# Moving the high and low weight tiles of a two-layer decoder trunk to 320 modulo 1024 bytes in SBUF

**Profile.** One profiled execution on the slowest core, in us unless ns is written; L12 is line 12 of the kernel. 1 busy time (PEld: TensorE's weight loads), 2 busy tenths in 40 slices (PEclk: granted clock), 3 DMA queues, 4 the chain that ended last, 5 costly groups with the idle time before them and its releaser, 6 DMA issues.

```text
span 793.0 us, 17171 instructions
## 1 busy us (share of the span) xinstructions
PE 767.4 (97%) x6550; PEld 751.1 (95%) x6550; DVE 538.5 (68%) x983; ACT 462.4 (58%) x608; POOL 226.7 (29%) x190
## 2 busy tenths in 40 slices
PE   7999989999999999999999999999999999999995
PEld 7989889999999999999999999999899999999995
DVE  5776867887888546557646646655678888788442
ACT  6642657666565456358647737735856665655451
POOL 2520224333222532222222221201232234222331
PEclk9999999999999999999999999999999999999998
DMA  9653425665655555856586295475625756554721
GB/s 292 205 160 110 150 80 193 212 197 175 199 188 183 182 184 176 241 175 145 173 237 141 84 258 122 148 218 157 168 70 188 238 173 199 176 195 147 239 93 53
DMA packets 135613, 137.27 MB, mean 173 GB/s; under 512 B 3521, under 2 KB 134932, under 8 KB 135572
## 3 DMA queue, kind: packets, MB, share of 16 engines
q1 hardware_dynamic: 127808, 130.03, 50.4%
q10 hardware_dynamic: 7764, 6.67, 6.6%
HBM read 135.57 MB, written 1.12 MB: 172 GB/s over the span
## 4 chain that ended last, share of the span: by engine, by line
PE 53%; DVE 24%; issue 11%; ACT 7%; DMA 2%; DVEq 1%; ACTq 0%; POOL 0%; POOLq 0%
DVE wlo L845 9%; PE bank L1301 7%; PE bank L1303 6%; PE bank L1302 6%; PE banks L1301 6%; PE banks L1303 6%; PE banks L1302 6%; DVE cb L1090 3%; PE bank L1523 3%; PE banks L1590 2%; PE bank L1525 2%; DVE bank L1084 2%; ACT cb L671 2%; PE bank L1524 2%; PE banks L1555 2%
## 5 line engine op out<-in xcount | busy, mean ns | idle before, releaser
L453 POOL TENSOR_TENSOR wlo<-raw,whi 128x512 fp32r<-128x512 f32 (+1 forms) x169 | 218.2, 1324 | 530.4 <-ACT whi L494 530.4
L494 ACT ACTIVATE whi<-raw 128x2048 fp32r<-128x2048 f32 (+1 forms) x136 | 238.0, 1751 | 198.0 <-PE banks L1303 81.0
L845 DVE TENSOR_TENSOR wlo<-raw,whi 128x1024 fp32r<-128x1024 f32 x161 | 197.9, 1267 | 15.8 <-ACT whi L494 15.1
L1301 PE MATMUL bank<-xsA,whi 128*128 128x256 f32 x568 | 159.5, 281 | 3.6 <-DVE wlo L920 3.4
L1303 PE MATMUL bank<-xsA,wlo 128*128 128x256 f32 x568 | 157.7, 278 | 0.0
L1302 PE MATMUL bank<-xsA,whi 128*128 128x256 f32 x568 | 157.7, 278 | 0.0
L1301 PE MATMUL bank<-xsB,whi 128*128 128x256 f32 x480 | 134.3, 280 | 0.4 <-DVE cb L1094 0.3
L1303 PE MATMUL bank<-xsB,wlo 128*128 128x256 f32 x480 | 132.7, 276 | 0.0
L1302 PE MATMUL bank<-xsB,whi 128*128 128x256 f32 x480 | 132.6, 276 | 0.0
L1301 PEld LDWEIGHTS bank<-xsA,whi 128*128 128x128 f32 x568 | 107.4, 189 | 5.1 <-issue 4.1
L1302 PEld LDWEIGHTS bank<-xsA,whi 128*128 128x128 f32 x568 | 107.5, 189 | 0.1
(11 more groups left out here) (209 smaller groups left out, 1577.4 us busy)
## 6 DMA issues: line engine op xcount, KB each, us to landing
raw<-in_f_w_up SPq DMA_DIRECT2D x44, 1024.0 KB, 5.1
raw<-in_w_kv SPq DMA_DIRECT2D x24, 1024.0 KB, 7.6
raw<-in_f_w_down SPq DMA_DIRECT2D x16, 1024.0 KB, 5.2
raw<-in_b_w_q SPq DMA_DIRECT2D x12, 1024.0 KB, 5.3
raw<-in_a_w_in SPq DMA_DIRECT2D x10, 1024.0 KB, 5.8
raw<-in_f_w_down SPq DMA_DIRECT2D x8, 768.0 KB, 4.9
Bi<-bias_by_distance ACTq DMA_DIRECT2D x16, 384.0 KB, 7.7
raw<-in_a_w_out SPq DMA_DIRECT2D x4, 1024.0 KB, 5.2
```

The lines of the kernel that those rows point to most:

```text
L453: o = g.tensor_tensor(wlo[s][:, ka:kb, :], raw[s][:, ka * CW:kb * CW] .rearrange("p (k c) -> p k c", c=CW), whi[s][:, ka:kb, :].bitcast(F3 ...
L494: o = a.activation(whi[s][:, k0:k1, :], raw[s][:, k0 * CW:k1 * CW] .rearrange("p (k c) -> p k c", c=CW), ACT.Copy)
L845: v.tensor_tensor(wlo[s][:, ka:kb, :], raw[s][:, ka * CW:kb * CW].rearrange("p (k c) -> p k c", c=CW), whi[s][:, ka:kb, :].bitcast(F32), A ...
L1301: t_.matmul(ps, hi_w, hi_x, start=first, stop=False)
```

**Timings so far.**

| what | value |
|---|---|
| time, median of three runs | 798.08 us |
| time of the profiled execution | 795.02 us |
| its span | 793.0 us |
| TensorE busy with matmuls | 767.4 us, 97% of the span |
| TensorE loading weights (overlaps) | 751.1 us, 95% |
| VectorE busy | 538.5 us, 68% |
| ScalarE busy | 462.4 us, 58% |
| GpSimd busy | 226.7 us, 29% |
| granted TensorE clock, mean | 0.993 |
| recorded matmuls, all | 6550 |
| of those in role A (lines 1301 to 1303) | 5088 |
| of those in role B (lines 1333 to 1335, 1523 to 1525) | 768 |

**Reference program.**

```python
z = rmsnorm(x, norm_g) @ w_in                       # 1024 x 3080
x = x + (h * sigmoid(o)) @ w_out                    # 1024 x 1024
u = conv3(rmsnorm(x, norm_g) @ w_up)                # 1024 x 5632, twice (one per layer)
x = x + (silu(gate) * val) @ w_down                 # 2816 x 1024, twice
kv = rmsnorm(x, kv_norm_g) @ w_kv                   # 1024 x 6144
q = rmsnorm(x, norm_g) @ w_q                        # 1024 x 3072
x = x + attention(q, kv) @ w_out                    # 1024 x 1024
return rmsnorm(x, final_norm_g)
```

**Change tried.** The three one-column tiles `epsc`, `onec` and `wroot` are placed behind the weight tiles, no longer in front of `whi` and between `whi` and `wlo`. Each takes 64 bytes. So `whi` moves from 384 to 320 modulo 1024 bytes, and `wlo` from 512 to 320. `X` and every tile behind it keep their addresses, as do `raw` and all that lies ahead of `bif`. No instruction, shape, wait or order of work is changed.

```diff
@@ -116,11 +116,11 @@
         vcols = place("vcols", [P, V_END])
         ident = place("ident", [P, P])
         bif = place("bif", [AH, 2])
+        whi = [place(f"whi{s}", [P, KD, CW], F32R) for s in range(RING)]
+        wlo = [place(f"wlo{s}", [P, KD, CW], F32R) for s in range(RING)]
         epsc = place("epsc", [P, 1])
-        whi = [place(f"whi{s}", [P, KD, CW], F32R) for s in range(RING)]
         onec = place("onec", [P, 1])
         wroot = place("wroot", [P, 1])
-        wlo = [place(f"wlo{s}", [P, KD, CW], F32R) for s in range(RING)]
         X = place("X", [P, KD, S])
         acc = place("acc", [P, S])
         sqf = place("sqf", [P, S])
```

**Estimate beforehand.** The prediction took TensorE, busy for 97% of the span, to bound the kernel. From 798.1 us it took off 1.5 us, the average gain with weights moving, for about 796.6 us, range 790 to 806 us.

**Effect.** The edit cost 2.7% of the run time.

The kernel became slower: 820.35 us, the median of four runs (820.29 to 820.41), against 799.12 us for the kernel before, again the median of four (796.19 to 800.71). The ratio is 1.0269, with a 95% interval of 1.0245 to 1.0294.

A forecast was written before the change was run, and what follows sets the result against it.

The forecast's parts named there:

- no change as the likeliest case: Whole kernel: time unchanged within 0.5%, chance 0.53, against 0.27 for faster and 0.20 for slower.
- TensorE bounds the kernel, so only the spacing of its matmuls can move the end: TensorE: busy 97% of the span, largest wait 3.4 us; only matmul spacing or a large feeder change moves the end.
- Two distances, one pace, so the pace is not set by the distance: Weights-stationary matmuls: loads at distances 320 and 448 both run at 113.3 ns, so no change in 5088 matmuls.
- The stream-stationary role may gain up to 3.6 us, 1.5 on average: Matmuls with weights moving: 4.7 ns each may vanish at 320, 768 x 4.7 ns = 3.6 us, chance two in five.
- VectorE, ScalarE and GpSimd hardly reach the end: The three other engines: they have slack, so address effects on them hardly reach the end; no size given.
- The strongest way to the other side: 256 is not a good distance, 24 us more, 822 us: Weights-stationary matmuls: 113.3 ns falls to 118, 5088 x 4.7 ns = 24 us more; no own chance, 0.20 for slower overall.

**Why the prediction was wrong.**

The prediction was 796.6 us, from 790 to 806, with no change as the likeliest case. The kernel took 820.35 us.

**The main cause.** The change brings the starts of the weight tiles to 256 modulo 512 bytes from the start of the stream tiles (called the distance here), where the high weights were at 320 and the low ones at 448. TensorE then starts the matmuls with weights stationary 119.9 ns apart on average instead of 113.6, at a granted clock that is no lower (0.996 against 0.993). Two runs show that it is the distance and not the addresses: the change with all its operands 64 bytes higher took 819.88 us at 119.9 ns, and the distances of before with all operands 64 bytes lower took 798.17 us at 113.65 ns, though its high weights lay at 320, where the change has them. Moving only the stream by 64 bytes, with both weight tiles where they were, made distances of 256 and 384 and cost 17.7 us; the whole change cost 21.

**"TensorE bounds the kernel, so only the spacing of its matmuls can move the end": right.** Its busy time grew by 29.4 us and its idle time fell by 4.1, which is the 25.3 us of the profiled span. Idle time gave back part of the loss, probably because slower matmuls leave the preparation of weights more time; the share of the chain on VectorE fell from 24% to 10%.

**"Two distances, one pace, so the pace is not set by the distance": this step failed.** The kernel before loads two weight tiles at distance 320 and then one at 448, over and over, and nearly all gaps between matmuls are 113 or 114 ns. That was read as two separate measurements of two distances. They are one measurement of one sequence. With the high weights alone moved to distance 256 and the low ones left at 448, the gaps before all three matmuls of a block rose together, to 118.6, 117.6 and 117.1 ns on average, and the time to 812.14 us: what the move costs does not show up in the gaps of the moved load alone. Nor does a distance have one pace: with both weight tiles at 320 the mean was 116.3 ns, made of stretches at 113.3 and at 117.8 ns with the same tiles, and with both at 448 it was 117.1 ns, of the same two paces. Above all, the forecast went from two distances to a third that the profile did not hold. Both 320 and 448 are 64 modulo 128; 256 is a multiple of 128, as are 0 and 384, and with both weight tiles at 0 or at 384 the kernel took 820.50 and 815.49 us.

**"The stream-stationary role may gain up to 3.6 us, 1.5 on average": wrong in sign.** Its spacing rose from 117.7 to 119.5 ns, over 768 matmuls 1.3 us. The start of the moving tile was not what made it slow: with all operands 64 bytes lower, at the distances of before, it measured 117.8 ns, and at distance 256 it was 119.5 both with the change and with all operands 64 bytes higher.

**"VectorE, ScalarE and GpSimd hardly reach the end": right.** Their busy times moved by 2.3, 1.5 and 1.8 us.

**"The strongest way to the other side: 256 is not a good distance, 24 us more, 822 us": this is what happened,** and it was given too small a chance. It was priced by the 118 ns of the other role, 4.7 ns more for each of 5088 matmuls. Measured was 6.3 ns more, which for 5088 matmuls is 32 us. Of these, 6.5 us came back in the gaps of 140 ns and more between matmuls of this role: there are 89 before and 52 after, and what they hold beyond the mean spacing fell from 16.4 to 9.9 us. That leaves 25.4 us, and the profiled span grew by 25.3. The medians differ by 4 us less, because the profiled execution of the kernel before, 795.02 us, was that much faster than its median.

The Trainium skill, "TensorE: Matmul & The Clock Gate", section "Step-by-step: what each phase is for", says that TensorE has two independent read ports to SBUF and that loading the next weights takes nothing from the read bandwidth of the running matmul. Here the records of loads and matmuls do overlap (782.5 and 796.8 us busy in a span of 818.3), but with the same instructions the relative placement of the two operands alone changes the spacing by 6.3 ns, which speaks against the two reads being free of each other. No run looked at the reads themselves, but the spacing is not independent of where the weights lie; the measurement decides.

The same page, section "Back-to-back issue gap", lists 262 cycles for 256 moving columns at the full clock of 2.4 GHz, as the gap of a matmul taken by itself; where each matmul has its own weight load, it says, both together set the spacing. The page's 262 cycles make an estimate of 109 ns. Here each matmul has its load, and the steady pace at its best was 113.3 ns, 4% above the estimate.

**What stays open.** Distance to the stream is not all of it. One start for high and low weights costs 7 to 9 us even at distances 320 and 448 (806.3 and 807.5 us), and exchanging the places of high and low weights, with the same two distances, costs 10 us. In these three placements TensorE runs some stretches at the 113.3 ns of the kernel before and others at about 118 to 119 ns, with the same tiles, and mostly changes the pace at a longer gap. So the placement decides which paces occur, and something else, perhaps how loads and matmuls fall in time after such a gap, decides which of them holds; no run tested this. A cost for each load that is simply added up gave forecasts of 108 and 111 ns for two of these placements and they measured 117.1 and 117.3, so it is refuted. Distances of 256 and 384 cost 17.7 us and the change 21; that the rest is due to the low weights going from 384 to 256, and not to their having the start of the high ones, was not separated.

**What to carry to other kernels.**

Where TensorE streams matmul after matmul, each with its own weight load, the order of the tiles in SBUF can matter although no instruction changes; here it was worth up to 2.7% (799.12 to 820.35 us). Read the distance between matmul starts in the timeline, and compare a few placements. With weights stationary, starts of weights and stream that are equal modulo 128 bytes were the slow ones here and those that differ by 64 modulo 128 the faster; among these, only high at 320 with low at 448 kept the fast pace almost throughout. Look at the spacing stretch by stretch, as a mean can hide two paces. Two values that agree in a profile say nothing of a third that it does not hold. Don't read the cost of one operand's place from its own gap in an interleaved sequence; move all operands together first, to tell an effect of the address from one of the distance.

**What the runs showed of the hardware.**

- Moving the weight and stream tiles by 64 bytes together changed nothing with weights stationary: 119.94 and 119.94 ns at distance 256, 113.63 and 113.65 at the distances of before.
- Distances 0 and 256 gave the same time, 820.50 and 820.35 us, and nearly every gap exactly 120 ns.
- At one placement (high and low weights both at 320 from the stream) TensorE ran at 113.3 ns in some stretches and at 117.8 ns in others; in one case the pace changed after a single gap of 165 ns, in the same stage. With both at 448 and with high and low exchanged there were two kinds of stretches as well.
- Where gaps lock at 120 ns the runs agree very closely (820.29 to 820.41 us, and 819.86 to 820.09 with all operands 64 bytes higher), while the kernel before varied from 796.19 to 800.71 us. Why was not looked into.
- With the stream stationary, the spacing was 115.4 ns with both weight tiles 448 bytes from the stream, the lowest for that role, against 117.7 before the change; that placement loses more in the other role.
